# A two-block transformer on one core: other places for the norm, the fold and the splits at eight joints

**Profile.** How to read it: one execution, slowest core, us unless ns; L and a number is a source line. 1 busy time by engine, 2 the same in 40 slices (tenths; PEclk the granted TensorE clock), 3 DMA queues, 4 the chain that set the end, 5 groups by cost and what they waited for, 6 DMA issues and landing times.

```text
span 3386.2 us, 40313 instructions
## 1 busy us (share of the span) xinstructions
PE 3237.0 (96%) x14573; PEld 2584.0 (76%) x14573; DVE 1812.1 (54%) x2464; ACT 1183.1 (35%) x1782; POOL 997.6 (29%) x722
## 2 busy tenths in 40 slices
PE   6999999999999999999999998999999999899998
PEld 5888866778887888866778887776777777778887
DVE  5454465565445443465655544445776757375443
ACT  3222244432233223344332222454333332343332
POOL 3994000059902800000069800000786000021000
PEclk9999999999999999999999999999999999999999
DMA  6764341157634633321266633212665344243332
GB/s 213 208 206 134 92 130 50 56 168 209 200 96 125 208 95 91 106 66 50 62 188 204 183 96 117 62 44 63 192 200 165 92 119 103 63 129 100 93 93 93
DMA packets 576068, 420.35 MB, mean 124 GB/s; under 512 B 29237, under 2 KB 536196, under 8 KB 574808
## 3 DMA queue, kind: packets, MB, share of 16 engines
q1 hardware_dynamic: 535332, 284.78, 28.6%
q0 software_dynamic: 35456, 124.01, 12.4%
q10 hardware_dynamic: 5172, 10.17, 1.0%
HBM read 413.10 MB, written 8.68 MB: 125 GB/s over the span
## 4 chain that ended last, share of the span: by engine, by line
PE 83%; DVE 11%; ACT 3%; issue 2%; ACTq 0%; DMA 0%; SPq 0%; DVEq 0%
PE bank L326 24%; PE bank L328 24%; PE bank L327 24%; PE bank L1415 2%; PE bank L1443 2%; DVE tmp L451 2%; DVE w_lo L307 2%; DVE h_lo L461 1%; PE bank L1429 1%; PE bank L432 1%; DVE folded L511 1%; DVE w_lo L298 1%; PE bank L358 1%; PE bank L360 1%; PE bank L359 1%
## 5 line engine op out<-in xcount | busy, mean ns | idle before, releaser
L326 PE MATMUL bank<-h_hi,w_hi 128*128 128x512 f32 x2656 | 1056.5, 398 | 55.8 <-DVE h_lo L461 23.1
L328 PE MATMUL bank<-h_hi,w_lo 128*128 128x512 f32 x2656 | 1043.8, 393 | 0.0
L327 PE MATMUL bank<-h_lo,w_hi 128*128 128x512 f32 x2656 | 1043.6, 393 | 0.0
L307 DVE TENSOR_TENSOR w_lo<-raw,w_hi 128x1024 fp32r<-128x1024 f32 x438 | 654.4, 1494 | 580.4 <-ACT w_hi L290 578.6
L290 ACT ACTIVATE w_hi<-raw 128x1024 fp32r<-128x1024 f32 x438 | 462.1, 1055 | 651.5 <-PE bank L328 651.5
L326 PEld LDWEIGHTS bank<-h_hi,w_hi 128*128 128x128 f32 x2656 | 502.4, 189 | 192.3 <-issue 37.8
L328 PEld LDWEIGHTS bank<-h_hi,w_lo 128*128 128x128 f32 x2656 | 503.0, 189 | 108.2
L327 PEld LDWEIGHTS bank<-h_lo,w_hi 128*128 128x128 f32 x2656 | 503.1, 189 | 103.1 <-issue 0.5
L696 POOL TENSOR_TENSOR mod_acc<-mod_acc,mod_w 128x1024 f32<-128x1024 f32 x168 | 430.3, 2562 | 14.6
L326 PE MATMUL bank<-hid_hi,w_hi 128*128 128x512 f32 x1056 | 413.5, 392 | 5.6 <-DVE w_lo L307 5.1
L328 PE MATMUL bank<-hid_hi,w_lo 128*128 128x512 f32 x1056 | 411.7, 390 | 0.0
(11 more groups left out here) (399 smaller groups left out, 3323.2 us busy)
## 6 DMA issues: line engine op xcount, KB each, us to landing
raw<-in_ffn_w_gu SPq DMA_DIRECT2D x176, 512.0 KB, 4.4
mod_w<-in_w_ada POOLq DMA_DIRECT2D x128, 512.0 KB, 4.0
mod_w<-in_mod_w POOLq DMA_DIRECT2D x96, 512.0 KB, 4.2
raw<-in_ffn_w_in SPq DMA_DIRECT2D x88, 512.0 KB, 3.8
raw<-in_ffn_w_down SPq DMA_DIRECT2D x64, 512.0 KB, 4.1
raw<-in_w_in SPq DMA_DIRECT2D x34, 512.0 KB, 3.7
raw<-in_ffn_w_out SPq DMA_DIRECT2D x32, 512.0 KB, 4.0
raw<-in_ffn_w_down SPq DMA_DIRECT2D x32, 384.0 KB, 3.4
```

Of the source, the lines that this page charges most:

```text
L307: loop(nc.vector.tensor_tensor(w_lo[:, u % 2, :], raw[:, u % 2, :], w_hi[:, u % 2, :].bitcast(F32), ALU.subtract), "split_lo", times)
L326: nc.tensor.matmul(dst, a_hi, b_hi, start=start, stop=False)
L327: nc.tensor.matmul(dst, a_hi, b_lo, start=False, stop=False)
L328: return nc.tensor.matmul(dst, a_lo, b_hi, start=False, stop=stop)
```

**Starting point.**

| | us |
|---|---|
| median of three runs | 3380.39 |
| lowest, highest | 3377.12, 3390.67 |
| the profiled execution | 3388.02 |
| its span | 3386.2 |
| PE busy in it | 3237.0 |
| DVE, ACT, POOL busy | 1812.1, 1183.1, 997.6 |

**Computes.**

```
h = modulate(rms_norm(x, g), shift, scale)         # before each of the phases below
x = x + gate * phase(h)
first stack, twice:   swiglu FFN, MLA mixer (attention + short convolution), swiglu FFN
second stack:         even mixer (two attentions), conv FFN, odd mixer (retention + S5), conv FFN
rms_norm(x, g) = x / sqrt(mean(x * x) + 1e-6) * g
modulate(h, shift, scale) = h * (1 + scale) + shift
shift, scale, gate  = slices of silu(c) @ w_ada + b_ada        # a matrix-vector product over 1024 x 9216
```

**Change tried.**

1. `fold_shift` is replaced by `fold_product` (a product of 128x1024 for one unit, L514, and a half sum of 128x512, L519) and `fold_sum` (128x256 and 128x128, L525 and L526), for each of the two units. Unit 0's product stands before the split of the last unit of the out phase but one, its sum and unit 1's product after it, unit 1's sum at the head of the convert. Each slot of `raw` is free for SP after its own product.
2. In `act_out` the square now stands before `h_hi`, in `dve_out` the add of the square before `h_lo`.
3. `norm_sum` moves from after kt 5 to after kt 3, `norm_spread` from after the unit to after kt 5, the sum of the folded columns into the second unit after kt 2. On ACT the copy of the norm comes before the split, that of the column after tile 1 of the convert.
4. The third and fourth unit are multiplied tile by tile in a mixed order in two banks (`next_pair_pe`, `NEXT_PAIR`); their splits stand in the convert before tiles 2 and 5 (ACT: after tile 3).
5. At an FFN's begin ACT loads the function table during the convert; the split of the fifth unit (for a conv FFN of the sixth as well) is made there.
6. `mod_fold` is cut in two, `mod_turn` (transpose, L638) and `mod_fold` (reduce, L644), half a body apart in the conv FFN. The sixth fold moves to the second body of the out phase.
7. MLA: the copy of the third unit's bank and the split of the fifth unit come earlier. The 3840 KB transfer is issued after the first square of the short convolution.

The diff, cut to what these steps touch:

```diff
             dst_lo, dst_hi = lambda m: h_lo[:, m, :], lambda m: h_hi[:, m, :]
+            fold_sum(dve, key, 1)
+            wait(dve, "shift_folded", (key, 1))
             for m in range(KT):
                 if m >= 2:
                     norm_low(dve, key, m - 2, shift, dst_lo, dst_hi)
+                if m in (2, 5):
+                    between(m)
                 norm_scale(dve, key, inv_rms[:, :], m, src, gain)
-                between(m)
...
-        def fold_shift(dve, key, u):
...
+        def products(j):
+            return tmp[:, 2 * j:2 * j + 2, :].rearrange("p a n -> p (a n)")
+
+        def fold_product(dve, key, j, u):
+
+            dve.wait_ge(sg.sem(f"unit_loaded{u % 2}"), 16 * (u // 2 + 1))
+            shift = spread(coef[:, ORDER.index(key[1]) % 3, 0:KT], 2, P)
+            done(nc.vector.tensor_tensor(products(j).rearrange("p (k n) -> p k n", k=KT),
+                                         raw[:, u % 2, :].rearrange("p (k n) -> p k n", k=KT), shift, ALU.mult),
+                 "shift_folded", (key, "product", j))
+            wait(dve, "shift_folded", (key, "product", j))
+            t = products(j)
+            done(nc.vector.tensor_tensor(t[:, 0:S], t[:, 0:S], t[:, S:2 * S], ALU.add), "shift_folded", (key, "half", j))
+
+        def fold_sum(dve, key, j):
+
+            t = products(j)
+            wait(dve, "shift_folded", (key, "half", j))
+            vstep(nc.vector.tensor_tensor(t[:, 0:2 * P], t[:, 0:2 * P], t[:, 2 * P:4 * P], ALU.add))
+            done(nc.vector.tensor_tensor(folded[:, j, :], t[:, 0:P], t[:, P:2 * P], ALU.add), "shift_folded", (key, j))
...
+                    if j == 0 and kt == 3:
+                        norm_sum(pe, key, 4, squares)
                     if j == 0 and kt == 5:
-                        norm_sum(pe, key, 4, squares)
+                        norm_spread(pe, key, 4)
+                    if j == 1 and kt == 2:
+                        wait(pe, "shift_folded", (key, 1))
...
+        NEXT_PAIR = [(0, 0), (0, 1), (0, 2), (0, 3), (1, 0), (1, 1), (1, 2), (0, 4), (1, 3), (0, 5), (1, 4), (0, 6), (0, 7),
+                     (1, 5), (1, 6), (1, 7)]
+
+        def next_pair_pe(pe, key, banks):
+
+            for j, kt in NEXT_PAIR:
+                s, c = (turn.pe + j) % 2, slice(kt * P, (kt + 1) * P)
+                if kt == 0:
+                    pe.wait_ge(sg.sem("split_lo"), turn.pe + j + 1)
                 if j == 0:
-                    norm_spread(pe, key, 4)
...
+                    wait(pe, "norm_lo", (key, kt))
+                ins = mm3(psum[banks[j]][:, :], w_hi[:, s, c], w_lo[:, s, c], h_hi[:, kt, :], h_lo[:, kt, :], kt == 0,
+                          kt == KT - 1)
...
-        FOLD_AT = [6, 9, 12, 15, 18, 21]
+        FOLD_AT = [6, 9, 12, 15, 18]
...
+                if isinstance(i, int) and i == 1 and len(sets) > 2:
+                    mod_turn(dve, key, len(mod_jobs(key)) - 1)
+                    mod_fold(dve, key, len(mod_jobs(key)) - 1)
...
+                        if nxt is not None and isinstance(i, int) and i == 3 and k == per - 2:
+                            fold_product(dve, nxt, 0, u0 + 4 * per + LOOK - 2)
...
                         if nxt is not None and isinstance(i, int) and i == 3 and k == per - 2:
-                            fold_shift(dve, nxt, u0 + 4 * per)
+                            fold_product(dve, nxt, 1, u0 + 4 * per + LOOK - 1)
+                            fold_sum(dve, nxt, 0)
...
+                    if m == 5:
+                        nc.scalar.activation(misc[:, 7:8], eps[:, :], ACT.Silu if kind != "conv" else ACT.Gelu_apprx_tanh)
...
-            if l == 0:
-
-                wait(act, "bias_stored", "all")
-                src = bass.AP(scratch.tensor, 0, [[640, 12], [0, P], [1, 640]])
-                dst = bass.AP(skewed.tensor, 0, [[P * 641, 12], [641, P], [1, 640]])
-                done(act.dma_start(dst, src), "bias_skewed", "all", 16)
...
             conv_square(act, key, 0)
+            if l == 0:
+
+                wait(act, "bias_stored", "all")
+                src = bass.AP(scratch.tensor, 0, [[640, 12], [0, P], [1, 640]])
+                dst = bass.AP(skewed.tensor, 0, [[P * 641, 12], [641, P], [1, 640]])
+                done(act.dma_start(dst, src), "bias_skewed", "all", 16)
```

More of the change, by code:

```diff
@@ L1078, in body @@
                         if nxt is not None and isinstance(i, int) and i == 3 and k == per - 2:
[L1079 to L1080 removed]
+                            fold_product(dve, nxt, 1, u0 + 4 * per + LOOK - 1)
+                            fold_sum(dve, nxt, 0)
+            repeat(dve, 4, body, first=ahead, last=True,
+                   alone=range(4) if last else (1,) if ahead or len(sets) > 2 else ())
             turn.dve += 4 * per
@@ L1135, in body @@
                     loop(ins, "unit_used", times)
-            repeat(pe, NF // 2, body, first=True)
+            repeat(pe, NF // 2, body, first=True, alone=(1,) if key in LAZY else ())
             turn.pe = u0 + 2 * NF
@@ L1882, in dve_mla @@
                      (key, n))
+            split_lo(dve)
             skip_square()
```

166 lines of the change are left out of this document (91 added, 75 removed).

**Forecast.** PE was taken as the bound, busy 3237.0 of 3386.2 us. Gains of 28.3 us at the joints and 12 at the folds, 40.3 in all, brought the median 3380.4 to 3340, range 3322 to 3368.

**Outcome.** The kernel now needs 1.4% less time.

The changed kernel takes 3337.41 us (median of four runs, 3331.61 to 3338.24) against 3381.09 for the kernel before; the ratio is 0.9859 with a 95% interval of 0.9846 to 0.9873. A later group of runs gave 0.9854 (0.9837 to 0.9871). The forecast was 3340, 2.6 us above the median. The profiled execution of the changed kernel took 3337.56 us with a span of 3335.8, so it stands at its own median, whereas that of before stood 7 us above: between the two traces lie 50.4 us, between the medians 43.7. The mean granted clock went from 0.981 to 0.986.

The account below looks back on a forecast made before the run.

Parts of the forecast that it names:

- The end of the out phase (steps 1 to 3) into f3: Joint into f3: x 1.4 us sooner, norm sum's wait 0.3, convert 2.2 us sooner, gain 5.2 us.
- The joints' sum: Eight joints between phases: 28.3 us gained of 63 us lost there to idle time and clock; bounds 0 and 63.
- one slow piece: Slow-clock stretch assumed to remain in f2 and f5, 1.65 us each; f7 and f9 keep two, 3.4 us each.
- the clock stays up: Rival: none of the six slow pieces left at f2, f5, f7, f9 occurs; 10 us more, 3330 us; chance 0.15.
- The folds: Six modulation folds in f7: reduce moved behind the split PE waits for; 12 us gained of 14, bounds 4 and 14.
- POOL holds DVE: Rival: POOL adds delay moved splits in f7, f9; no joint gain there, 4 us at folds; 3357 us; chance 0.15.
- The sixth fold: In f7, its 2.5 us moves to the out phase, hidden where DVE idles 3.83 us before a split.
- The 3840 KB transfer: At its new place ACT's split at 509.23 waited for no DMA: effect 0, bounds 0 and 2.4 us of loss.
- The seventh unit in f7 and f9: DVE late for this unit by an estimated 2.4 us: two splits of 1.23 more in front of it.
- Step 3's sooner norm sum: At the joints, PE asks for the norm sum six matmuls sooner, starting the convert 1.36 us earlier.
- The rivals of the prediction that end at 3352 to 3417: Wait only moves, 3352 (0.17); POOL blocks DVE, 3357 (0.15); order irrelevant, 3368 (0.08); mixed order slows clock, 3417 (0.05).
- The sign "1.9 or more": Expected sign in the trace into f2 and f7: PE's norm sum waits 1.9 us or more.

Follow-up runs that it names:

- the repeat: The changed kernel itself, unedited, run again beside the late-everywhere version on one chip: 3336.38 us, ratio 0.9854 to the kernel before.

**Why the prediction was right, point by point.**

**The end of the out phase (steps 1 to 3) into f3: right.** The split is followed by 2.4 us of fold, forecast 2.6; the prices 0.42 and 0.29 for the small sums were set at 0.41 and 0.27; the norm sum waits 0.32, forecast 0.3. The runs with the fold behind the split and with the square last bring back 1.9 and 0.75 us, which are the sizes it used. Against the pair, the convert came 3.7 us sooner, not 2.2: the slow piece of clock after the norm sum went too ("more if the clock holds").

**The joints' sum: right in sign, too small.** By count of the same matmuls in the two traces, against the forecast:

| into | forecast | measured |
|---|---|---|
| m1, m4 | 8.4 | 6.8 + 6.4 |
| f2, f5 | 2.6 | 4.6 + 4.3 |
| f3 | 5.2 | 6.0 |
| f7, f9 | 9.6 | 6.4 + 7.7 |
| o8 | 2.5 | 1.0 |
| sum | 28.3 | 43.1 |

Four terms were mis-sized. First, "one slow piece" left in each of f2 and f5 and two in f7 and f9: of these six, three occurred, two in f7 and one in f9, which is the rival *the clock stays up* in half. Where they fall differs between executions: in the repeat f2 has its piece. Second, "there is no idle place ahead of unit 0's product" was wrong: 1.1 of 1.9 us are hidden there, and the norm sum waits 1.60, not 1.9 to 2.2. The trace of before has DVE idle for 0.70 us ahead of that x:

```profile
677.81 0.75 DVE L1051 SCALAR_TENSOR_TENSOR x<-bank,coef,x 128x512 f32<-128x512 f32 x1 [0.70 <-PE bank L328]
```

Third, m1 and m4 get more up to the fifth unit than they keep, since PE then waits 0.84 us for the norm of q, and in both the clock falls right after it (in the repeat in neither). Fourth, into o8 a wait for ACT of 2.2 us (0.7 before), with a slow piece behind it, takes most of the gain; with the third and fourth unit one after the other that wait is 0.7 again.

**The folds: right in size, wrong in cause.** 12 us were forecast, and the body's five waits with their slow pieces are gone. But "a transpose of 1.23 and a reduce of like length stand before the split that PE waits for" was half of it. Without POOL's adds the old order has no wait at five of six places. The rival *POOL holds DVE* named a mechanism that is there, since the split behind the fold falls from 2.73 to 1.22 us without the adds, but what it expected of the change did not come: at the five places the split takes 1.51 us where it took up to 2.76, and at the one shown it starts before POOL's add, which then takes 3.27; the two splits moved into f7's begin take 1.2 each. Splits over 2.9 us in f7 fell from seven to two (the longest 3.46), and they do not stand in a row. The change took away 1.2 of the 2.4 us of the fold, and with it most of what the add had cost the split.

**The sixth fold: half right.** It was taken as hidden. Of its stall of 2.36 us, 1.30 stands again at the start of f7's out phase, the fold's new place; in the repeat that wait is gone. In f5, PE waits 1.16 us at the same point, where it had no wait before.

**The 3840 KB transfer: outside its bounds.** Taken as 0 with 2.4 us at most; it cost 1.90 idle and a slow piece of some 1.7, together 3.6. The step that failed read the split at 509.23 as having no wait, when there was no transfer beside it. The kernel before has the number to use: 2.40 us at the old place is the wait of ACT there.

**The seventh unit in f7 and f9: right in size, 2.3 for a forecast of 2.4, in part by luck.** The forecast put it down to two more splits in DVE's row; in f7 at least 1.0 of it is POOL's, and in the repeat it is 3.08 there.

**Step 3's sooner norm sum** was counted as 1.36 us per joint in the convert's start. The run without it is not slower, so it moves a wait and gains none. In the forecast the term makes the convert of f3 sooner and the waits into f2 and f5 longer; the second is so (under 0.3 us without it, 1.60 with it), and the first bought no time that the run without it lacks.

**Over all.** The median came out 2.6 us from the forecast, and part of that is luck. From the first matmul's start to the last, the two traces differ by 50.2 us where the sum had 40.3. By count of the same work, the joints gained 43.1 and f7's body behind its joint 13.9 (8.8 idle, 5.1 clock; forecast 12), o8's body and the start some 1.5 more. Given back were 2.5 us in m1 and 2.3 in m4, 2.5 between f5's joint and f7, and 1.0 in f2 and f9, some 8 us that the forecast did not have but for the bound at the transfer. So the joints' term was 15 us too small, the losses 8 us too small, and the 7.6 us by which the execution profiled before stood above its median were carried through, while the changed kernel's stood at its own.

The rivals of the prediction that end at 3352 to 3417 are refuted one by one, the first in its conclusion only: the wait of 1.60 us did stay before the norm sum into f2, f5, f7 and f9, yet these four joints gained 23 us, where by that rival the 12.2 forecast for them would be lost. POOL did not take the gain, the order has effect, and the mixed order doesn't lower the clock. The sign "1.9 or more" at the norm sum into f2 and f7 did not come.

Single steps undone cost 14 to 21 us each, some 94 us for five, against 44 for all together. They are not shares of the gain: with the other steps in place, the piece put back is the only one left in the way, and some of the waits have a slow piece behind them.

**What to carry to other kernels.**

Follow the chain back from the bound engine's wait and take out what stands in it, not what takes long: here DVE does more work than before and PE waits less. Price a wait of PE with the clock: a wait longer by 0.75 us cost 1.6 to 1.9 us per joint on the mean of eight, since the clock fell after some of them. Compare traces over the same work, by count, and not over windows that only look alike. Before a piece of work is blamed for a stall, take away what runs beside it as well; at five of six places the wait went with POOL's adds as with half of the fold, and at the sixth the fold alone cost 2.3 us.
